# Delta projections: another order of a pair's products, and modulation by channel halves with two products ahead of beta

### What is the reference?

```python
p_lat = modulate(x, norm1_w, sh1, sc1) @ w_in        # rms_norm(x, w) * (1 + scale) + shift
p_ctx = modulate(ctx, norm1_w, csh1, csc1) @ w_in[:, :CTX_COLS]
# delta branch: columns q, k, v, z (4 heads x 128 each), then beta and decay (16)
qkv = silu(depthwise_conv(cols[..., :3 * C_WIDTH], conv_w))      # 5 taps
q, k = l2_normalize(q) * 128 ** -0.5, l2_normalize(k)
beta, g = sigmoid(beta_cols), -exp(a_log) * softplus(a_cols + dt_bias)
o = gated_delta_chunked(q, k, v, g, beta, ...)                   # both directions
y = rms_norm(o, norm_w) * silu(z)
```

### What does the change do?

The modulation weights come in the order shift low, scale low, shift high, scale high, so that the low half of the channels is modulated on its own, and the key weights are loaded among them. The first head's first two products are put ahead of the beta projection; latent tiles come first and context last. Within a pair the order of the eight parts is changed, with copies, sums and convolutions after it; GpSimd forms the value sums right after the last key sum. In the attention projections, norm and gate of four of the eight blocks of the delta output move behind the value products.

```diff
-                    if m % NP in (0, 3):
-                        sum_outputs(m // NP * 2 + m % NP // 3)
+                    if m % NP == 0:
+                        sum_outputs(m // NP)
 
...
+                    elif t % 2 and t < 2 * HEADS:
+                        sum_outputs(HEADS + t // 2)
 
...
-    BY_ACT = 3
-    ORDER = [2, 3, 4, 5, 0, 1, 6, 7, 8, 9]
-    SUMS_AFTER = [1, 3, 5, 7]
+    BY_ACT = 2
+    ORDER = [2, 3, 4, 5, 6, 7, 8, 9, 0, 1]
+    SUMS = [0, 2, 1, 3]
     LATENT = [slice(CTX, CTX + 512), slice(CTX + 512, TOK)]
-    MODULATED = [(LATENT[0], 0, 4), (slice(0, CTX), 1, 6), (LATENT[1], 0, 10)]
-    LOADS = ["x0", "x1", "w0", "x2", "x3", "w1", "x4", "x5", "w2", "x6", "x7", "w3", "x8", "x9"]
+    MODULATED = [(LATENT[0], 0, 4), (LATENT[1], 0, 8), (slice(0, CTX), 1, 10)]
+    LOADS = ["x0", "x1", "w0", "x2", "x3", "w1", "k", "w2", "x4", "x5", "w3", "x6", "x7", "x8", "x9"]
...
-    BETA = [CHUNKS[1], CHUNKS[0], CHUNKS[2]]
+    BETA = [(CHUNKS[1], 2), (CHUNKS[2], 4), (CHUNKS[0], 3)]
     PAIRS = [(0, 1, 2, 3), (4, 3, 1, 2)]
...
+                turn(0)
+                turn(1)
+                turn_vectors()
+                pe.wait_ge(f("silu_ready"), 1)
+                sums(0)
+                turn(2)
+                turn(3)
+                turn_sums(0)
+                spread_rows()
+                sums(1)
+                turn_sums(1)
+                pe.wait_ge(s("load_w1"), 16)
+                for c in range(HK):
+                    modulated(pe, 0, c)
+                product(PAIRS[0][0], low(w[K]), x11, True)
+                sums(2)
+                turn(4)
+                turn(5)
+                turn_sums(2)
+                sums(3)
+                turn(6)
+                turn_sums(3)
+                turn(7)
+                turn(8)
+                for c in range(HK, KD):
+                    modulated(pe, 0, c)
+                product(PAIRS[0][1], high(w[K]), x21, True)
+                pe.wait_ge(s("beta_loaded"), 16)
+                pe.wait_ge(f("mod_part"), MOD_TILES)
+                project_beta(0)
+                turn(9)
+                pe.wait_ge(f("h_stored"), 9)
+                project_beta(1)
+                pe.wait_ge(f("mod_scaled"), 2)
+                pe.wait_ge(f("rows_stored"), 1)
+                project_beta(2)
+                pe.wait_ge(s("beta_rows_stored"), 3)
...
                     a, b, c, x = PAIRS[0]
-                    ps.after("load_w1")
-                    ps.after_last("copied", 4)
-                    ps.after_last("rooted")
-                    product(a, low(w[1]), x11, True)
-                    ps.after_last("combined", 4)
-                    product(b, high(w[1]), x21, True)
-                    ps.after_last("combined", 3)
-                    context(x, 1)
+                    if it:
+                        ps.after("load_w1")
+                        ps.after_last("copied", 4)
+                        ps.after_last("rooted")
+                        product(a, low(w[K]), x11, True)
+                        ps.after_last("combined", 5)
+                        product(b, high(w[K]), x21, True)
+                    ps.after_last("copied", 8)
+                    ps.after("key_sums", 0)
+                    pe.wait_ge(s("x_summed"), 1)
+                    product(c, ws1, x1, True)
                     ps.after("copied", 0)
                     ps.after("key_sums", 1)
                     pe.wait_ge(s("x_summed"), 2)
                     product(a, ws2, x2, False)
-                    ps.after_last("copied", 6)
-                    product(c, ws1, x1, True)
-                    ps.after("copied", 3)
-                    ps.after("key_sums", 3)
-                    product(c, high(w[1]), x22, False)
+                    ps.after_last("combined", 3)
+                    context(x, K)
                     ps.after("load_w0")
                     ps.after("copied", 2)
                     ps.after("key_sums", 2)
                     pe.wait_ge(s("x_summed"), 3)
-                    product(a, low(w[0]), x3, False)
-                    ps.after("combined", 2)
+                    product(a, low(w[Q]), x3, False)
+                    ps.after("copied", 1)
+                    ps.after("key_sums", 3)
+                    product(c, high(w[K]), x22, False)
+                    ps.after("combined", 1)
                     pe.wait_ge(s("x_summed"), 4)
-                    product(a, high(w[0]), x4, False)
+                    product(a, high(w[Q]), x4, False)
 
                     a, b, c, x = PAIRS[1]
                     ps.after("load_w2")
                     ps.after_last("z_done")
-                    product(a, low(w[2]), x11, True)
-                    ps.after("copied", 1)
-                    product(b, high(w[2]), x21, True)
+                    product(a, low(w[V]), x11, True)
+                    ps.after("copied", 3)
+                    product(b, high(w[V]), x21, True)
                     sum_squares(0)
                     if last_head:
                         decay_sums()
-                    ps.after("combined", 1)
-                    context(x, 2)
+                    ps.after("combined", 0)
+                    ps.after("value_sums", 0)
+                    product(c, ws1, x1, True)
+                    sum_squares(1)
                     ps.after("copied", 5)
                     ps.after("value_sums", 1)
                     product(a, ws2, x2, False)
-                    sum_squares(1)
                     spread(0)
-                    ps.after("combined", 0)
-                    product(c, ws1, x1, True)
-                    ps.after("copied", 8)
-                    ps.after("value_sums", 3)
-                    product(c, high(w[2]), x22, False)
+                    ps.after("combined", 2)
+                    context(x, V)
                     spread(1)
                     ps.after("load_w3")
                     ps.after("copied", 7)
                     ps.after("value_sums", 2)
-                    product(a, low(w[3]), x3, False)
-                    ps.after("combined", 5)
-                    product(a, high(w[3]), x4, False)
+                    product(a, low(w[Z]), x3, False)
+                    ps.after("copied", 6)
+                    ps.after("value_sums", 3)
+                    product(c, high(w[V]), x22, False)
+                    ps.after("combined", 4)
+                    product(a, high(w[Z]), x4, False)
 
...
+                take_x_root(7)
+                modulate(0, 1)
+                take_x_root(8)
+                take_x_root(9)
+                for i in (1, 2):
+                    for half in range(2):
+                        modulate(i, half)
...
-                    copy(raw[0][:, RAW_CTX], x, 2, CTX)
+                    ps.after_last("convolved", 2)
+                    copy(raw[1][:, RAW_HIGH], c, 2)
                     copy(raw[0][:, RAW_HIGH], a, 3)
-                    ps.after_last("convolved", 2)
-                    copy(raw[1][:, RAW_HIGH], c, 4)
+                    copy(raw[0][:, RAW_CTX], x, 4, CTX)
                     copy(raw[1][:, RAW_LOW], a, 7)
                     ps.after("convolved", 1)
                     ps.after_last("silu", 3)
...
                         act.wait_ge(s("decay_summed"), 1)
                         nc.scalar.activation(cums[:, :, :], p_s[0:TOK // P * 8, 0:2 * P]
                                              .rearrange("p (d n) -> p d n", d=2), ACT.Copy).then_inc(s("sums_stored"), 1)
-                    copy(raw[0][:, RAW_CTX], x, 10, CTX)
                     square(1, Q)
+                    ps.after_last("z_done", 0)
+                    copy(z_high, c, 10)
+                    take_root(1)
                     copy(raw[0][:, RAW_HIGH], a, 11)
-                    take_root(1)
-                    ps.after_last("z_done", 0)
-                    copy(z_high, c, 12)
+                    copy(raw[0][:, RAW_CTX], x, 12, CTX)
                     ps.after("convolved", 3)
                     ps.after("silu", 1)
                     sigmoid(V, 0, SPLIT)
-                    ps.after("convolved", 4)
-                    ps.after("silu", 1)
-                    sigmoid(V, SPLIT, CW)
-                    ps.after("combined", 5)
+                    ps.after("combined", 4)
                     ps.after_last("z_done")
                     nc.scalar.activation(gate, z_high, ACT.Sigmoid).then_inc(s("z_sigmoid"), 1)
+                    ps.after("convolved", 4)
+                    sigmoid(V, SPLIT, CW)
...
-                    last_sum(ps, "key_sums", w[1], 2)
+                    last_sum(ps, "key_sums", w[1], 4)
                     ps.after("load_w2")
                     ps.after("load_w3")
-                    ps.after("part", 4)
                     sums(ps, "value_sums", w[2], w[3])
                     silu(0, K, 0, CW)
                     silu(1, Q, LAT, CW)
-                    last_sum(ps, "value_sums", w[2], 10)
```

(170 more changed lines are left out.)

35 lines of the change are left out of this document (13 added, 22 removed).

### Where does the old version spend its time?

How to read it: one execution, slowest core, us unless ns; L and a number is a source line. 1 busy time by engine, 2 the same in 40 slices (tenths; PEclk the granted TensorE clock), 3 DMA queues, 4 the chain that set the end, 5 groups by cost and what they waited for, 6 DMA issues and landing times. The chain is left out here.

```text
span 2649.0 us, 55526 instructions
## 1 busy us (share of the span) xinstructions
PE 2449.6 (92%) x23047; PEld 1292.9 (49%) x23047; DVE 1326.8 (50%) x2371; ACT 564.4 (21%) x1128; POOL 614.3 (23%) x798
## 2 busy tenths in 40 slices
PE   6999878889999799899999999997999999999996
PEld 3444467776444577544444444444444443343442
DVE  5666656664993688368872222256222222222321
ACT  4222222231220577411112211132000000000000
POOL 0222256552110100221011010000232322233232
PEclk8999979999999899999999999998999999999998
DMA  7111000001100000202333231341869899867633
GB/s 255 32 32 32 26 27 12 20 20 34 56 16 0 16 1 1 70 18 56 88 88 86 82 119 40 116 168 66 296 241 395 333 373 398 303 241 292 215 90 84
DMA packets 198529, 320.40 MB, mean 121 GB/s; under 512 B 13600, under 2 KB 135943, under 8 KB 198119
## 3 DMA queue, kind: packets, MB, share of 16 engines
q1 hardware_dynamic: 183011, 294.06, 30.8%
q0 software_dynamic: 15168, 23.60, 4.1%
q10 hardware_dynamic: 164, 0.05, 0.0%
HBM read 299.63 MB, written 22.50 MB: 122 GB/s over the span
## 5 line engine op out<-in xcount | busy, mean ns | idle before, releaser
L3061 DVE STREAM_TRANSPOSE rows_turned<-rows 128x256 f32<-128x256 f32 x74 | 33.0, 445 | 447.1 <-PE p_gate_up L3178 447.1
L3178 PE MATMUL p_gate_up<-region,rowsT 128*32 128x512 f32 x1688 | 189.6, 592 | 2.5 <-DMA region<-in_w_up 2.5
L3215 ACT ACTIVATE sigmoid<-p_gate_up 128x256 f32<-128x256 f32 x73 | 28.1, 385 | 736.7 <-PE p_gate_up L3178 736.7
L2533 DVE SCALAR_TENSOR_TENSOR region<-gated,taps,region 128x1024 f32<-128x1024 f32 x120 | 155.1, 1292 | 3.7
L3147 POOL DMA_INDIRECT sum_rows<-y,rows_to_add x73 | 117.6, 1611 | 155.7 <-DVE y L3242 148.9
L3178 PE MATMUL p_gate_up<-hT,rowsT 128*32 128x512 f32 x1232 | 141.7, 597 | 9.3 <-DVEq L3220 3.8
L2301 PE MATMUL p_part<-hT,w_gate 128*128 128x512 f32 x288 | 128.2, 595 | 1.0 <-ACT sum_logits L2429 1.0
L713 DVE TENSOR_REDUCE part_max<-p_scores 128x1 f32<-128x512 f32 (+3 forms) x128 | 105.2, 822 | 37.3 <-PE p_scores L577 32.4
L996 PE MATMUL banks<-hT,w_c 128*128 128x512 f32 x256 | 114.5, 597 | 5.9 <-ACT raw L1159 2.9
L3178 PEld LDWEIGHTS p_gate_up<-region,rowsT 128*32 128x32 f32 x1688 | 59.5, 110 | 117.8 <-issue 111.2
L2301 PE MATMUL p_part<-hT,w_sum 128*128 128x512 f32 x256 | 115.1, 592 | 0.0
(11 more groups left out here) (461 smaller groups left out, 4605.0 us busy)
## 6 DMA issues: line engine op xcount, KB each, us to landing
region<-in_w_down SPq DMA_DIRECT2D x48, 512.0 KB, 8.4
region<-in_w_gate SPq DMA_DIRECT2D x42, 512.0 KB, 15.5
region<-in_w_up SPq DMA_DIRECT2D x42, 512.0 KB, 16.3
hT<-in_w_gate SPq DMA_DIRECT2D x35, 512.0 KB
hT<-in_w_up SPq DMA_DIRECT2D x35, 512.0 KB
w_b<-in_w_mod SPq DMA_DIRECT2D x32, 512.0 KB, 4.0
hT<-in_w_down SPq DMA_DIRECT2D x30, 512.0 KB
w_unit<-in_w_gate SPq DMA_DIRECT2D x27, 512.0 KB, 15.7
```

Source lines behind the costliest of these rows:

```text
L2533: ch.run(V.scalar_tensor_tensor(o, src, tap, o, ALU.mult, ALU.add))
L3061: nc.vector.transpose(k.xm[:, :, :].rearrange("p c t -> p (c t)"), k.xg[:, :]).then_inc(s("x_taken"), 1)
L3178: last = nc.tensor.matmul(p_gu[part, :].rearrange("p (m c r) -> p m c r", m=2, r=BLK), xT[:, c, :], unit[:, :, j], start=(c == 0), stop=(c ...
```

### What were the times without the change?

| what | value |
| --- | --- |
| median of 3 runs | 2648.42 us (2646.31 to 2650.66) |
| profiled execution | 2650.82 us, span 2649.0 us |
| TensorE busy | 2449.6 us, 92% of the span |
| VectorE, ScalarE, GpSimd busy | 1326.8, 564.4, 614.3 us |
| second head of the front stage | 128.84 to 193.34 us |
| all four heads end at | 322.9 us |
| four passes of the query convolution (1,024 columns) beside a GpSimd product of 3.62 us | 7.76 us |
| one such pass elsewhere (line 2533, mean) | 1.29 us |
| attention projections (line 337, 366) | 640 to 862 us |

### What happened to the run time?

Slower: a run takes 0.75% more time than it did.

The changed kernel takes 2671.4 us (2669.14 to 2674.92, 4 runs) against 2649.54 us (2646.31 to 2650.89, 4 runs) before: a ratio of 1.0075, 95% interval 1.0062 to 1.0089. It is slower by 22 us. The profiled execution took 2671.19 us, with a span of 2669.3 us.

A forecast was written before the change was run, and what follows sets the result against it. TensorE was taken to set the pace where the change acts, idling only in short waits after the first 60 us. From 2648.4 us, 4 (start) and 1 (heads) off, 1 (drain) added: about 2644 us, range 2636 to 2651.

The forecast's parts named there:

- the term of the four heads: Four heads of the projections: each head changes by -1.6 to +0.5 us, say -0.3, so 1 us gained in all.
- the four short waits: TensorE's waits on copies and sums in the heads, 15.4 us, 3.85 a head; the product in between should cover them.
- the two waits: New in each head: about 2.5 us for the query squares, some 2 us for the next sum beside GpSimd's value sums.
- The start: Start of the projections: two products stand earlier, so the third begins near 66 instead of 69.99 us; 4 us gained.
- The 15 us from the turn of tile 8 to the third product: Start of the projections: product 3.5 us, beta products 7.5, turn 1.1, copy 0.6 and transposes 2.4 remain, about 15 us.
- The turn itself: Tile 8 turned at 50 to 52 us: ScalarE modulates before its root, and key weights load ahead of later tiles.
- the longer drain of the last head: End of the last head: it drains about 1 us later, counted as a loss.
- The moved output norms: Attention projections: the moved norms hide under the value products; nothing was counted for them in the sum.
- The forecast of the slow side: Strongest way to slower: both new waits in full beside no gain at the start, 2651 us; chance of slower 0.14.

### Why was the prediction wrong?

The prediction forecast 2644 us with a range to 2651; 2671.4 were measured. The step that failed is the term of the four heads, put at 1 us gained: from the third product to the end of the last they took 15.5 us longer. The main cause is that the new order of the projections puts longer waits on TensorE than it takes away, 27.1 us against 16.8, and that products at a lower clock follow some of them. With three of these waits removed, that stretch took 241.7 us, against 268.4 in the changed kernel and 252.9 before. Each of two removed alone shortened it by 6.6 and 12.1 us, and the third shortened the first head by 6.3.

- **The waits within a later head were forecast nearly right.** The prediction said that the four short waits would go (3.85 us a head) and that two would come: about 2.5 us for the query squares, summed after one product instead of two, and some 2 us behind the value sums on GpSimd, which would slow the key convolution beside them. Measured in the second head: 2.47 and 2.52 us. Putting the squares back behind two products took the first away; shrinking GpSimd's sums brought the four convolution passes from 6.87 back to 4.19 us and took the second away. The balance drawn from them was too kind: with the two waits at the sizes given it comes to +0.65 us a head, outside the stated "-1.6 to +0.5 us, say -0.3". The second head came out at +0.6 us, and the third and fourth at +2.2 and +3.6, the rest of that being clock.

- **The first head's wait was not seen at all.** The prediction said that one product between a copy and its user covers the copy. In the first head it could not: the copy of the first bank stands in ScalarE's queue behind the exponentials and the logarithm of the decay. These wait for VectorE, which forms the four input sums first. Those sums began at 69.5 us instead of 59.1, behind the modulation of the context, which is now last, and took 11.6 us instead of 9.1 beside GpSimd's key sums. The copy came at 83.5 us, and the fourth product had waited 7.39 us for it. Before, the same copy was as far back in the queue, but its chain ended at 70.6 us, while TensorE was still in its first three products. With the copy put ahead of the exponentials the wait was gone, and the second head began 8.35 us earlier, 6.3 of them won in the first head.

- **The start was forecast as a gain of 4 us, and brought none.** The 15 us from the turn of tile 8 to the third product held nearly (16.3). The turn itself was put at 50 to 52 us; it came at 56.69, and the third product at 73.03 instead of 66. Tile 8 waits 4.2 us for its norm, which stands behind the modulation of the second half on VectorE and ScalarE, and the first product of the early two ran in part at half clock, 5.64 us. With the two products moved back behind the beta projection the way from the turn of the second block of modulation sums to the third product took 0.6 to 2.9 us longer, so little of their 7 us is won. Over five profiles with the same start the third product began between 67.80 and 73.24 us, so that the 3.0 us against the kernel before (69.99) are within the scatter. In the earliest of them TensorE ran the second modulation sum at full clock, 1.92 us instead of 3.64 in the changed kernel.

- **The clock was left out of the sum.** TensorE's granted clock was 1.00 through the second, third and fourth head before, and 1.00, 0.97 and 0.95 after: three products of 3.7 us took 5.4, each behind a wait of 2.1 to 2.5 us. The stage behind the heads took 325.9 us instead of 317.4. Of these 8.5 us, 1.6 are the longer drain of the last head (4.2 instead of 2.6 us between the last product and the next instruction of TensorE), of which the prediction had said 1. The rest goes with a lower clock, 0.57 instead of 0.66 in its first 40 us and 0.74 instead of 0.92 between 60 and 100 us; that the clock is its cause is not shown. Six kernels with the new heads had 321.7 to 325.9 us there, two with the old ones 317.4 and 317.9, so it belongs to the change. The waits within the heads do not set it: with all three removed it was still 321.7, and with only the first head's removed and the two early products moved back it was 322.3. Why the clock stays low there is open.

- **The moved output norms were called neutral; in the trace they gain 5 us.** From the first attention projection to the last value product it took 216.6 us with them and 221.7 without, alone on the kernel before as well. What went is a wait of 3.5 us and the half clock behind it. By time it was not resolved (ratio 0.999, 0.9976 to 1.0003).

The forecast of the slow side, both waits in full and no gain at the start, gave 2651 us. It happened as described and was still 20 us short: the first head's copy and what the clock lost were in neither sum.

### What carries over to other kernels?

When a consumer is moved ahead in one engine's queue, look up for the first pass of a loop what stands ahead of its producer in the other queues; the steady pass does not show it. Putting one product between a pair moves the wait to whatever pair now has one product less, so the slack of every handshake has to be written down again, and an operation moved on a quiet engine has to be checked against what the others run at that moment: here GpSimd's sums took VectorE's passes from 4.19 to 6.87 us. Waits of 2 to 3 us on TensorE are to be priced with the slow products that can follow them: here 1.7 us behind three of the seven such waits in the heads.

### What did the runs show of the hardware?

Passes of VectorE that read two tensors from the on-chip memory were slowed beside GpSimd: four over 770 columns took 4.19 us alone and 6.87 beside three sums of GpSimd, and these took 1.49, 1.86 and 1.97 us instead of 1.26 to 1.29. The Trainium skill, GPSIMD Engine Reference, section Specifications, says that the two engines share their interfaces to SBUF and contend when VectorE's instruction has two SBUF inputs. The trace agrees: the passes read the raw row and the row that they add to, and with GpSimd's sums cut to an eighth of their columns they were back at 4.19.

In the changed kernel the product that followed a wait of TensorE took up to 5.6 us, against 3.7 at full clock (2.4 GHz; the other level is 1.2); the granted clock was 0.64 to 0.68 over those that took 5.4 or more. It was not so behind every such wait: in the second head, behind waits of 2.52 and 2.47 us, none did. After the last head the granted clock fell to 0.50, and it stayed there for some 27 us in the kernel before and 34 in the changed one, with the same work to do.
